# Modulation rows of a two-block model summed through a selector, a third of them fetched in the decoder's first layer, and the first norm applied after the turn

### What is the reference?

```python
def first_block(x, norm_g, w_in, ..., w_out):
    u = rms_norm(h, norm_g)                       # h = x
    proj = einsum('bsd,de->bse', u, w_in)
    ...                                           # attention, ssd, rglru
    h = h + einsum('bse,ed->bsd', mix, w_out)

def decoder_layer(x, c, ...):                     # twice
    mod = silu(c) @ w_ada + b_ada                 # c: 1024, w_ada: 1024 x 6144 for each layer
    shift1, scale1, gate1, shift2, scale2, gate2 = split(mod, 6)
    h = modulate(rms_norm_2(x, norm1_g), shift1, scale1)
    p = h @ w_in
    ...                                           # retention, rwkv7, short conv
    x = x + gate1 * (merged @ w_o)
    h = modulate(rms_norm_2(x, norm2_g), shift2, scale2)
    x = x + gate2 * hier_moe(h, w_router_..., w_exp_...)   # 32 experts, top 2 of one group
```

### Which lines change?

The first block handles 8 of the 12 groups (64 row steps instead of 96). A group's partition sum goes through a matrix that is one in a single column of 32, so group g lands in row g of its quarter of the bank, and six groups are accumulated there before one copy, one pair of transposes and one more copy. The last four groups, 16 pieces of 1 MB, are fetched and summed in the retention of layer 0, and turned in the third quad of experts of that layer. The router's vectors are made for each layer by itself, layer 0's in the first block, their products in the router stage, in the place of four of nine matmuls that only keep PE busy. In the first block x is turned as it comes, copied to its own place, and then multiplied by gain and the spread reciprocal root; the narrow columns of w_in come padded in one contiguous load; the identity is loaded ahead of x; and x is added when the banks of w_out are read, so the identity matmuls are gone.

```diff
-ADA_AT = (19, 21, 23, 26, 30, 33, 36, 39, 41)
+ADA_AT = (21, 25, 29, 33, 39)
 ADA_STEPS = {t: [("sum", g)] for g, t in enumerate(ADA_AT)}
-ADA_STEPS |= {t + 1: [("turn", g)] for g, t in enumerate(ADA_AT)}
+LATE_STEPS[1], LATE_STEPS[4] = [("sum", 5), ("rows", 0)], [("turn", 0)]
+LATE_STEPS[14], LATE_STEPS[22] = [("sum", 6)], [("sum", 7), ("keep", 0)]
...
+def row_picker(k, r):
+    return k.picker[:, 31 - r:63 - r]
...
             if kind == "turn":
-                pe.wait_ge(sem.ada_stored, g + 1)
-                rows = k.const("ident").rearrange("p (i c) -> p i c", c=32)[:, :, 0]
+                pe.wait_ge(sem.ada_stored, 1)
                 for c in range(2):
-                    ins = nc.tensor.matmul(k.ps[:, 7, 4 * c:4 * c + 4], k.ada_rows[:, c * P:(c + 1) * P], rows, start=True, stop=True)
+                    ins = nc.tensor.transpose(k.ps[:, 7, 256 + c * P:256 + (c + 1) * P], k.ada_rows[:, c * P:(c + 1) * P], k.const("ident"))
...
-                ins = nc.tensor.matmul(k.ps[r, 7, 0:256], k.ones[:, 0:32], k.ada_sum[:, g % 2, i * 256:(i + 1) * 256], start=True, stop=True)
+                    ins = nc.tensor.matmul(k.ps[r, 7, 0:256], row_picker(k, g % GROUPS_L), k.ada_sum[:, g % 2, i * 256:(i + 1) * 256],
+                                           start=g % GROUPS_L == 0, stop=g in (GROUPS_L - 1, ADA_FIRST - 1), skip_group_check=True)
...
-        act.dma_start(k.w_dtf[:, :, 0:X_H], w_in[:, :, COL_DT:COL_DT + X_H]).then_inc(sem.dtf_loaded, 16)
-        act.dma_start(k.w_dtf[:, :, ROW_F:ROW_F + A_H], w_in[:, :, COL_F:COL_F + A_H]).then_inc(sem.dtf_loaded, 16)
+        act.dma_start(k.w_dtf[:, :, :], io["w_dtf"].rearrange("p (k c) -> p k c", k=ND)).then_inc(sem.dtf_loaded, 16)
...
-        pe.wait_ge(sem.diag_done, 1)
-        for j in range(ND):
-            for t in range(NT):
-                ins = nc.tensor.matmul(k.ps[:, j, t * P:(t + 1) * P], k.x_tok[:, t, j * P:(j + 1) * P], k.diag[:, t, :], ...
+        for t in range(NT):
+            pe.wait_ge(of_token(t), 16)
+            for j in range(ND):
+                ins = nc.tensor.transpose(turned(j)[:, t * P:(t + 1) * P], k.x_tok[:, t, j * P:(j + 1) * P], k.const("ident"))
...
+        for t in range(NT):
+            ins = nc.tensor.matmul(rstd[:, t * P:(t + 1) * P], k.x_rstd[:, t:t + 1].broadcast_to([P, P]), k.const("ident"), ...
...
+        for j in range(ND):
+            nc.vector.scalar_tensor_tensor(k.u_in[:, j, :], k.x[:, j, :], gain[:, j:j + 1], rstd, ALU.mult, ALU.mult)
...
-            f.fill(pe, 16 + (r + 1) * 5 / 8)
+            f.fill(pe, 16 + (r + 1) * 6 / 8)
...
-            f.scale(dve, 4 + 2 * (r + 1))
+            f.scale(dve, 4 + (r + 1))
...
-                for j in range(ND):
-                    for half in range(NT):
-                        nc.tensor.matmul(k.ps[:, 3 + j // 2, ...], k.x_tok[:, half, j * P:(j + 1) * P], k.const("ident"), ...
...
-            nc.vector.tensor_copy(k.x[:, 2 * b:2 * b + 2, :]..., k.ps[:, 3 + b, :])
+            nc.vector.tensor_tensor(part, part, k.ps[:, 3 + b, :], ALU.add)
...
@@ norm_in, layer 0
-        if y.l == 0:
-            router_products(k, y, pe)
...
-            router_weights(k, y, dve)
...
+LATE_BEHIND = {7: 2, 8: 3, 9: 3, 10: 3, 11: 3, 12: 2}
+LATE_ROWS = (4, 12, 20, 32)
+def late_piece(k, y, sp, p):
+    if p >= ADA_SLOTS:
+        sp.wait_ge(sem.ada_step, ADA_ROWS * (p - ADA_SLOTS + 1))
+    elif p == 2:
+        sp.wait_ge(sem.y_done, y.past.y_done + NC)
+    sp.dma_start(k.late_ring[p % ADA_SLOTS][:, :, :], ada_pieces(k)[...]).then_inc(sem.ada_loaded[p % ADA_SLOTS], 16)
+def late_sum(k, y, pe, g):
+    pe.wait_ge(sem.ada_step, ND * (g + 1))
+    for i in range(4):
+        ins = pe.matmul(k.ps[r, LATE_BANKS[g], 0:256], row_picker(k, ...), k.late_sum[g][:, i * 256:(i + 1) * 256], start=True, stop=True)
+def late_add(k, y, dve, g):
+    dve.wait_ge(sem.ada_summed, g + 1)
+    dve.tensor_tensor(k.rest_t[:, :], k.rest_t[:, :], k.ps[:, LATE_BANKS[g], 0:256], ALU.add)
...
@@ retention, layer 0: late_sum 0 behind "decayed", 1 behind ret_var, 2 and 3 behind fill "rest";
@@ late_rows 0 at the head of the rwkv norm, 1 before the decay masks, 2 before ret_rstd, 3 behind ret_ready
...
@@ router
-        keep_busy(k, pe, 1, 9)
+        router_products(k, y, pe)
+        keep_busy(k, pe, 0, 5)
```

More of the change, by code:

```diff
@@ L237, with turned_mods, ada_pieces @@
 FirstSignals = namedtuple("FirstSignals", FIRST_SIGNALS + ["ring_loaded", "ada_loaded"])
+def row_picker(k, r):
+    return k.picker[:, 31 - r:63 - r]
+def turned_mods(k, l, ps):
+    out = k.mods[:, l * 6 * ND:(l + 1) * 6 * ND].rearrange("p (g i c) -> p c i g", g=GROUPS_L, c=2)
+    return out, ps.rearrange("p (c i r) -> p c i r", c=2, i=4)[:, :, :, 0:GROUPS_L]
+def ada_pieces(k):
+    ada = k.io["w_ada_2"].rearrange("l g j p (r c) -> l g j p r c", r=ADA_ROWS)
+    return [ada[l, g, j] for l in range(LAYERS) for g in range(GROUPS_L) for j in range(ND // ADA_ROWS)]
 class First:
@@ L304, in take_sums @@
         for kind, g in steps:
[L305 to L310, removed]
-                nc.scalar.activation(k.ada_rows[:, :], k.ps[:, 7, 0:256], ACT.Copy).then_inc(sem.ada_stored, 1)
+            if kind == "rows":
+                act.wait_ge(sem.ada_summed, GROUPS_L)
+                nc.scalar.activation(k.ada_rows[:, :], k.ps[:, 7, 0:256], ACT.Copy).then_inc(sem.ada_stored, 1)
+            elif kind == "turn":
+                act.wait_ge(sem.mods_turned, 1)
+                out, src = turned_mods(k, 0, k.ps[:, 7, 256:512])
+                nc.scalar.activation(out, src, ACT.Copy).then_inc(sem.mods_copied, 1)
+            elif kind == "keep":
+                act.wait_ge(sem.ada_summed, ADA_FIRST)
+                nc.scalar.activation(k.rest_t[:, :], k.ps[:, 7, 0:256], ACT.Copy)
     def scale(self, dve, rows):
@@ L369, in first_loads @@
     slabs = first_slabs(k)
-    ada = io["w_ada_2"].rearrange("l g j p (r c) -> l g j p r c", r=ADA_ROWS)
-    pieces = [ada[l, g, j] for l in range(LAYERS) for g in range(N_ADA // LAYERS) for j in range(ND // ADA_ROWS)]
+    pieces = ada_pieces(k)
     @block.sync
@@ L498, in _ @@
         nc.scalar.activation(k.x_rstd[:, :], k.x_rstd[:, :], ACT.Exp, scale=-0.5).then_inc(sem.rstd_done, 1)
[L499 to L502, removed]
+        for j in range(4, ND):
+            act.wait_ge(sem.raw_turned, min(j, ND - 2) + 1)
+            nc.scalar.activation(k.x[:, j, :], turned(j), ACT.Copy).then_inc(sem.raw_right, 1)
     @block.tensor
@@ L508, in _ @@
         nc.tensor.transpose(k.ps[:, 7, 0:ND], k.rows[0:ND, :], k.const("ident")[0:ND, 0:ND]).then_inc(sem.gain_turned, 1)
-        pe.wait_ge(sem.gain_copied, 1)
-        pe.wait_ge(sem.diag_done, 1)
-        for j in range(ND):
[L512 to L515, removed]
+        for t in range(NT):
+            pe.wait_ge(of_token(t), 16)
+            for j in range(ND):
+                ins = nc.tensor.transpose(turned(j)[:, t * P:(t + 1) * P], k.x_tok[:, t, j * P:(j + 1) * P], k.const("ident"))
+                if t == NT - 1 and j != ND - 2:
+                    ins.then_inc(sem.raw_turned, 1)
+        pe.wait_ge(sem.gain_copied, 1)
+        pe.wait_ge(sem.rstd_done, 1)
+        for t in range(NT):
+            ins = nc.tensor.matmul(rstd[:, t * P:(t + 1) * P], k.x_rstd[:, t:t + 1].broadcast_to([P, P]), k.const("ident"),
+                                   start=True, stop=True)
+        ins.then_inc(sem.rstd_spread, 1)
     @block.vector
@@ L520, in _ @@
         nc.vector.tensor_copy(gain, k.ps[:, 7, 0:ND]).then_inc(sem.gain_copied, 1)
[L521 to L524, removed]
         dve.wait_ge(sem.gain_copied, 1)
-        for j in range(0, ND, 2):
-            dve.wait_ge(sem.u_turned, j + 1)
-            nc.vector.tensor_scalar(k.u_in[:, j, :], k.ps[:, j, 0:S], gain[:, j:j + 1], None, ALU.mult).then_inc(sem.u_left, 1)
+        for j in range(4):
+            dve.wait_ge(sem.raw_turned, j + 1)
+            nc.vector.tensor_copy(k.x[:, j, :], turned(j)).then_inc(sem.raw_left, 1)
+        dve.wait_ge(sem.rstd_spread, 1)
+        for j in range(ND):
+            dve.wait_ge(*((sem.raw_left, j + 1) if j < 4 else (sem.raw_right, j - 3)))
+            nc.vector.scalar_tensor_tensor(k.u_in[:, j, :], k.x[:, j, :], gain[:, j:j + 1], rstd, ALU.mult, ALU.mult
+                                           ).then_inc(sem.u_done, 1)
 def rotation_tables(k, f, dve):
@@ L1030, in modulation, with layer_modulation, router_weights @@
     step(ins)
-    dve.wait_ge(sem.mods_copied, N_ADA)
     for l, cols in enumerate(k.cols_2):
-        mod = k.mod[:, l, :]
         nc.vector.tensor_scalar(k.keep[:, l, :], cols["mu"], -1.0, 1.0, ALU.mult, ALU.add)
[L1035 to L1038, removed]
-    step(ins)
+    dve.wait_ge(sem.mods_copied, 1)
+    layer_modulation(k, dve, 0, step)
+    router_weights(k, dve, 0, step)
+def layer_modulation(k, dve, l, step):
+    mod, cols = k.mod[:, l, :], k.cols_2[l]
+    step(dve.tensor_tensor(mod, k.mods[:, l * 6 * ND:(l + 1) * 6 * ND], cols["b_ada"], ALU.add))
```

(117 more changed lines are left out.)

164 lines of the change are left out of this document (86 added, 78 removed).

### What does the profiler show before the change?

How to read it: one execution, slowest core, us unless ns; L and a number is a source line. 1 busy time by engine, 2 the same in 40 slices (tenths; PEclk the granted TensorE clock), 3 DMA queues, 4 the chain that set the end, 5 groups by cost and what they waited for, 6 DMA issues and landing times.

```text
span 1949.3 us, 24229 instructions
## 1 busy us (share of the span) xinstructions
PE 1614.2 (83%) x10773; PEld 1091.2 (56%) x10773; DVE 538.5 (28%) x1076; ACT 320.1 (16%) x635; POOL 17.6 (1%) x25
## 2 busy tenths in 40 slices
PE   7989889999999996656665699999999866565665
PEld 6776678887888862212222277878888322221222
DVE  4796883543121120000000047132012100000001
ACT  2432322322210020000000042221011100000001
POOL 0010000000000000000000000000000000000000
PEclk9999889999999998888887799999999988787888
DMA  7798964312359479999999962134783999999997
GB/s 272 267 383 338 342 255 141 130 46 87 130 189 393 173 306 431 431 430 430 430 433 431 425 229 87 46 130 165 276 313 152 414 430 430 431 430 431 432 431 300
DMA packets 90364, 585.75 MB, mean 300 GB/s; under 512 B 12248, under 2 KB 15120, under 8 KB 69648
## 3 DMA queue, kind: packets, MB, share of 16 engines
q1 hardware_dynamic: 87664, 580.34, 73.4%
q10 hardware_dynamic: 2592, 3.81, 0.5%
HBM read 583.05 MB, written 1.08 MB: 300 GB/s over the span
## 4 chain that ended last, share of the span: by engine, by line
PE 47%; DMA 33%; DVE 3%; ACT 1%; issue 0%; ACTq 0%; DVEq 0%
DMA expert_halves<-in_w_exp_down 18%; PE ps L1355 12%; DMA expert_halves<-in_w_exp_up 11%; PE ps L2280 9%; PE ps L2667 8%; DMA expert_halves<-in_w_exp_gate 4%; PE ps L2293 4%; PE ps L2318 3%; PE ps L2687 1%; PE ps L1358 1%; PE ps L2646 1%; PE ps L1346 1%; PE ps L1897 0%; DVE base_products L2065 0%; DVE gram L2020 0%
## 5 line engine op out<-in xcount | busy, mean ns | idle before, releaser
L2667 PE MATMUL ps<-expert_halves,gathered 128*32 128x512 f32 x2048 | 307.0, 754 | 201.0 <-DMA expert_halves<-in_w_exp_up 125.3
L2667 PEld LDWEIGHTS ps<-expert_halves,gathered 128*32 128x32 f32 x2048 | 75.9, 134 | 421.1 <-issue 193.3
L1355 PE MATMUL ps<-h,ring 128*128 128x256 f32 x1152 | 261.5, 383 | 0.0
L1355 PEld LDWEIGHTS ps<-h,ring 128*128 128x128 f32 x1152 | 216.2, 190 | 35.5 <-issue 4.5
L2828 DVE TENSOR_TENSOR gate_up_rows<-gate_up_rows,ps 128x512 f32<-128x512 f32 x16 | 11.0, 688 | 730.0 <-PE ps L2667 730.0
L2667 PE MATMUL ps<-expert_halves,gate_up_turned 128*32 128x512 f32 x1024 | 145.0, 717 | 75.0 <-DMA expert_halves<-in_w_exp_down 67.1
L2280 PE MATMUL ps<-h,ring 128*128 128x256 f32 x768 | 166.7, 379 | 0.0
L2280 PEld LDWEIGHTS ps<-h,ring 128*128 128x128 f32 x768 | 145.9, 190 | 19.8
L272 PE MATMUL ps<-u,ring 128*128 128x256 f32 x640 | 146.2, 383 | 0.8 <-ACT xbc_raw L362 0.8
L272 PEld LDWEIGHTS ps<-u,ring 128*128 128x128 f32 x640 | 119.5, 190 | 22.1 <-issue 4.2
L2667 PEld LDWEIGHTS ps<-expert_halves,gate_up_turned 128*32 128x32 f32 x1024 | 34.9, 128 | 172.5 <-issue 82.9
(11 more groups left out here) (489 smaller groups left out, 1486.3 us busy)
## 6 DMA issues: line engine op xcount, KB each, us to landing
expert_halves<-in_w_exp_gate SPq DMA_DIRECT2D x30, 4096.0 KB, 43.1
expert_halves<-in_w_exp_up SPq DMA_DIRECT2D x30, 4096.0 KB, 43.2
expert_halves<-in_w_exp_down SPq DMA_DIRECT2D x26, 4096.0 KB, 43.4
ring<-in_w_in SPq DMA_DIRECT2D x31, 2048.0 KB, 8.2
ada_ring<-in_w_ada SPq DMA_DIRECT2D x48, 1024.0 KB, 7.2
ring<-in_w_gate SPq DMA_DIRECT2D x12, 2048.0 KB, 8.1
expert_halves<-in_w_exp_down SPq DMA_DIRECT2D x8, 2048.0 KB, 9.1
ring<-in_w_branch SPq DMA_DIRECT2D x6, 2048.0 KB, 7.9
```

Of the source, the lines that this page charges most:

```text
L1355: ins = nc.tensor.matmul(k.ps[:, IN_BANK[t], 0:S], slab[:, j, c:c + w], k.h[:, j, :], start=j == 0, stop=j == ND - 1)
L2667: ins = nc.tensor.matmul(k.ps[r, bank, :], left[:, at + j, r], rows[:, i, :], start=at + j == 0, stop=last and j == 3)
```

### How fast was the old version?

| what | value |
|---|---|
| measured time, median of three | 1950.65 us |
| span of the profiled execution | 1949.3 us |
| PE / DVE / ACT busy | 83% / 28% / 16% of the span |
| 0 to 25 us: PE, DMA busy | 13.29 us, 0.98 |
| first tile of the projection starts | 17.18 us |
| 60 to 200 us: PE, DVE, DMA | 127.35 us, 112.57 us, 0.87 |
| 200 to 400 us: PE, DVE, DMA | 183.75 us, 131.77 us, 0.55 |
| 480 to 550 us: PE, DVE, DMA | 70.00 us, 11.66 us, 0.34 |
| 780 to 900 us: PE, DMA | 77.80 us, 1.01 |
| one row step of w_ada on DVE, 128x1024 | 1284 ns in the middle |
| one sum of 256 columns over the partitions, PE record | 379 ns, overlapping the next |
| landing of a ring load, 400 to 570 us | 7.6 to 8.1 us |

### What did the forecast say?

TensorE's work order was taken to bind up to layer 0's experts, the loads from there to each layer's end. Gains of 26 us less allowed costs gave 22 us net, so 1928 us, range 1918 to 1941.

### Faster or slower?

Faster: a run takes 1.6% less time than it did.

The changed kernel takes 1919.41 us (median of 4, 1918.01 to 1920.83) against 1952.29 us before (median of 4, 1950.59 to 1956.39), a ratio of 0.9836 with a 95% interval of 0.9824 to 0.9847.

The account below looks back on a forecast made before the run.

Parts of the forecast that it names:

- the masks' waits: First block: TensorE's 6.7 us of waits for masks should shrink by 3, VectorE having fewer row steps there.
- the late part in layer 0: Layer 0: late row steps and loads fit into gaps, last pieces arrive just as TensorE asks; 2 us allowed as cost.
- the last sum: First block: the last sum waits for more VectorE work than before; 1 us allowed as cost.
- TensorE's own order binds up to the experts: Up to layer 0's experts, TensorE's work order binds (busy 70.00 of 70 us from 480 to 550); loads bind afterwards.
- The turns: First block: TensorE waits 11.2 us at the turns for ScalarE's copies; one turn replaces all, gain 10 us.
- The start: Start of the kernel: TensorE waits 11.7 us in all; half counted as gain, 6 us.
- the identity matmuls: First block: 16 identity matmuls of 128x128 for x go, gain 3.5 us.
- The router's products: The router's products of 1.74 and 1.75 us leave the chain, gain 3.5 us.
- The longer router stage: Router stage: it grows longer; 1 us allowed as cost.
- the sixteen matmuls of its sums: Sums over the partitions: 16 matmuls only move from the first block to layer 0, no net gain or cost.
- the last piece might come late: Layer 0: if no late load overlapped its row steps, TensorE would lose 34 us, about 1963 us; slower given 0.04.
- The shift was kept through the experts: From layer 0's experts to each layer's end loads bind with unchanged bytes, so the shift should be kept to the end.

Follow-up runs that it names:

- the kernel without the late part: The changed kernel with layer 1's last four modulation groups not fetched, stepped through or summed in layer 0: 1914.08 us.
- the selector alone: Kernel before, with six groups summed into rows of one bank and turned once; all twelve groups' loads and row steps stay in the first block: 1945.98 us.
- the new start alone: Kernel before, with x turned raw, narrow columns padded, identity loaded ahead of x, and x added when the banks are read: 1949.45 us.

### Why the time fell, and where the forecast of 1928 us went wrong

The forecast named 22 us of gain; the kernel took 1919.41 us, 32.9 us less than the 1952.29 before. The direction and the range (1918 to 1941) held, but the sum was made of the wrong parts: one term, worth nothing net in the forecast, brought 21.3 us, and the others brought about 12 where 22 were counted. That the time came within 9 us is luck in part, since the two errors have opposite signs.

- **The main cause is the move of a third of the row steps, with their 16 MB of loads, from the first block to layer 0.** The forecast gave it 3 us, for the masks' waits, and took 3 off again, 2 for the late part in layer 0 and 1 for the last sum. It is worth 21.3: with all twelve groups put back into the first block and all else changed, the kernel took 1940.71 us. Before, each mask round of the state-space part took VectorE 4.05 us without a gap, 2.60 of them row steps that nothing in the round waited for, and TensorE, with 3.0 us of work in a round, idled about 1 us of it (1.04 in the round before 102.84 us). In the attention heads VectorE was busy for 57.11 of 63.6 us and TensorE for 56.21; after the change the heads take 49.1 us, VectorE is busy for 34.13 of them and TensorE for 49.08. With 32 steps of the same shape added on constants, with no load, the kernel without the late part went from 1914.08 to 1931.92 us. So steps alone bring back 17.8 of the 26.6 us by which the kernel with all groups in the first block is slower than the one without a late part.
- **The step that failed** is the reading of the first block: the forecast said that TensorE's own order binds up to the experts, and took the masks' waits of 6.7 us for all that the row steps cost. In the mask rounds and the heads VectorE was the pace, and a part of what it cost stood as waits for ScalarE. One such wait of 3.95 us ended with ScalarE's copy at 211.4 us, but ScalarE had itself stood still for 9.28 us until 208.94, while VectorE worked off five row steps ahead of the value that ScalarE needed.
- **The turns were put at 10 us, from 11.2 us of waits for ScalarE.** With the selector alone the kernel took 1945.98 us against 1952.68, 6.7 us less. Most of these waits went, and in their place TensorE waited for VectorE (9.8 us for masks, before 6.7). A row of waits tells what ended an idle stretch, not what would come next if it were taken away.
- **The start at 6 us and the identity matmuls at 3.5 us** gave 3.2 together when done alone (1949.45 against 1952.68 us). The first tile did start 5.2 us earlier in the changed kernel, near to what was counted. But the load of the positions, until then hidden, then became a wait, 4.1 us with the new start alone and 2.2 in the changed kernel. And the identity matmuls, 3.73 us of work, had filled the time in which TensorE would have waited for a gate from ScalarE: without them it waits 2.5 us there, and only 0.9 us is won.
- **The router's products, 3.5 us, were right**: the distance between the two kernels' chains grows from 36.4 us (321.27 against 284.90) to 39.9 (332.40 against 292.46) across them. The longer router stage, put at 1 us, takes 1.3 (40.8 us from the first matmul of w_o to the first of the experts, 39.5 before). TensorE waits 1.2 us for the last sum in the first block, put at 1.
- **The late part was put at 2 us; leaving it out brings 5.3**: without it the kernel took 1914.08 us. About 2.3 of them are the sixteen matmuls of its sums (0.57 us for four), which the forecast had counted as only moved; the rest is the wait, put at 2, with 1.69 us of idle time and 1.9 lost in the gates that follow, where the clock fell. It was foreseen that the last piece might come late. It came at 493.9 us, with four steps of 1.3 us still to do, because its load could start only when steps had freed one of three places, and took 10.21 us to land, where 7.8 had been counted for a load.
- **The shift was kept through the experts**, as forecast: 31.0 us at the second stretch of loads in layer 0 (788.92 against 757.94), 30.3 between the spans.

The terms add up. By the selector alone (6.7), the new start alone (3.2), the products (3.5) and the router stage (-1.3) the kernel with all groups in the first block should gain 12.1 us, and it gains 12.0.

The clock has a share. In the kernel before the granted clock was 0.83 and 0.66 from 200 to 220 us and 0.78 and 0.71 from 270 to 290, so TensorE stood at 1.2 GHz for about 20 us in all, a loss of up to 10.2 us ((0.17 + 0.34 + 0.22 + 0.29) x 10). It had been busy 7.07 of the 10 us ahead of the first drop, and 4.27 of the 10 in which the second began. After, the clock is 1.00 from 30 to 280 us and 0.83 in the tens around, a loss of up to 3.4. From 340 to 700 us it is the other way about, up to 1.7 us before and 5.1 after, the drop in the gates among them. So up to 3.4 of the 32.9 us are the clock's (6.8 ahead of 340 us). Worked out in the same way, up to 5.1 of the 21.3 us of the move and up to 3.5 of the 17.8 us of the added steps are the clock's. That the clock fell less because TensorE idled less is likely and not shown: no run holds the clock and changes the waits.

What stays open is how the move's gain divides between steps and loads. With all groups in the first block and every second step cut to one column the kernel took 1929.87 us, not the 1912 to 1922 expected: VectorE then waited 43.5 us for pieces. Cutting half of the steps brought 10.8 us, and 15.8 more lie between that kernel and the one without a late part; the loads, the places of the sums and the stretch of the projection in a mask round share these. Nor does a run show what the move would bring with the old turns in place. VectorE works its program off in order, so a step whose piece is missing holds the mask behind it as a long step does. By the page "TensorE: Matmul & The Clock Gate" of the Trainium skill (section "Architectural detail: the array is 16× 32×32, not 1× 128×128") ScalarE and VectorE are strictly first in, first out; the waits of 3.04 and 3.62 us for masks in that run agree. Moving the third took away both, the steps and 16 of 48 MB of loads.

The page "Perfetto Trace Analysis" of the Trainium skill (section "Optimization Strategy") says that a kernel can have regimes with a different most-contended engine in each. The trace agrees: before the change VectorE is busy for 28% of the span, but for 90% of the heads' 63.6 us, with TensorE at 88% there, and from 780 to 900 us the loads take a DMA share of 1.01. The page "VectorE: DVE Perf Modes" (section "The TRN2 errata") of the Trainium skill gives (N+151)/0.96 ns for an fp32 add of two tensors; the masks' 512 columns come to 691 ns by it and took 684 and 686 in the middle. For 1024 columns it gives an estimate of 1224 ns; the row step, another operation with a multiply and an add, took 1284.

### What carries over to other kernels?

Work that is off the critical path, put into the rounds of an engine to use its gaps, must fit into the gap of every round: compare the round's length on both engines, not the busy share over a hundred microseconds. A wait that is removed, and a lead ahead of a stretch paced by another engine, bring only what the next bound leaves. Follow a wait through the engine that ended it: what that engine had waited for may be the cause. Matmuls that fill a wait are worth no more than what sticks out of it. Work moved to a later stage should have its last load placed so that its steps end before the sum that waits for them.

### What did the runs show of the hardware?

Four fp32 matmuls of 128x32 weights and 256 columns, each into its own quarter of the partitions, took 0.57 us together, where four with 128x128 weights take 1.73 us. Three times less, not four. Narrow weights in one place do not do this: the sixteen records with 128x40 weights at the start of the projection take 3.58 us (17.18 to 20.76), as many with 128x128 weights 3.46. The page "TensorEngine Tiling (Array Packing)" of the Trainium skill (section "Key Properties") says that different tiles can load weights and multiply in parallel, and the trace agrees.

The granted clock fell near the start (0.83 from 20 to 30 us) in the changed kernel, where TensorE was busy 7.78 of those 10 us, with the late part left out (6.68 of 10) and with the new start alone (5.89). It did not fall in the three other kernels with this start, busy for 6.86 (all groups in the first block), 6.59 (every second step one column wide) and 6.54 us (steps added). So the drop, which takes up to 1.7 us of the start's gain, does not follow from the start alone, and what decides it stays open.
